# A hybrid decoder block on eight cores: x reloaded in four parts, two tiles' squares summed by TensorE, two groups of VectorE sums moved

## The edit

Four things. (1) x of tiles 2 and 3 is reloaded in two halves each, a half as soon as the four chunks in its place have been scaled; `dve_add` waits for its own half, and the first phase of the second pair of FFN1 runs its `w_out` products tile by tile. (2) For tiles 0 and 1 the mixer norm's squares are summed by TensorE (eight matmuls, three buffers) in place of GpSimd, VectorE and one matmul; tiles 2 and 3 stay. (3) The token sums of a second pair (`dve_hsum`, in both FFNs) come behind the products of gate and up of the first pair's last block (b = 10). (4) The weight sums of FFN2's blocks 0 and 1 come behind the addition of the last chunk of tile 2 after `w_o`.

```diff
-        XR = {t: dma(sp, f"x{t}_again") for t in (2, 3)}
+        XR = {t: [dma(sp, f"x{t}{i}_again") for i in range(2)] for t in (2, 3)}
...
             for t in range(2, NT):
-                yield lambda: XS[t - 2].has(0) and HN.has(("mix", t - 2, 7))
-                yield sp.wait_ge(HN["mix", t - 2, 7], XS[t - 2][0])
-                sp_move(x32[:, (t - 2) * 4096:(t - 1) * 4096], x_d[t], 1 << 21, 330e3, XR[t], 0)
+                for i in range(2):
+                    o, sl = (t - 2) * 4096 + i * 2048, slice(i * 2048, i * 2048 + 2048)
+                    yield lambda: XS[t - 2].has(0) and HN.has(("mix", t - 2, 4 * i + 3))
+                    yield sp.wait_ge(HN["mix", t - 2, 4 * i + 3], XS[t - 2][0])
+                    sp_move(x32[:, o:o + 2048], x_d[t][:, sl], 1 << 20, 330e3, XR[t][i], 0)
...
         def norm(tag, t, xap, xin, gcol, prio):
-            nsq_n[0] += 1 if tag == "mix" else KC
+            nsq_n[0] += 1 if tag == "mix" and t >= 2 else KC
             nrs_n[0] += 1
-            if tag == "mix":
+            if tag == "mix" and t >= 2:
                 spawn(act_mixsq(t, xap, xin), prio)
                 spawn(pool_mixsum(t), prio)
                 spawn(dve_mixsum(t, q), prio)
...
         def dve_wsum(q, k):
             yield lambda: n < 2 or n - 2 in ws_was
+            if q[0:2] == ("f2", 0) and q[2] < 2:
+                yield lambda: WOA.has((2, 7))
...
         def dve_hsum(tag, half):
             ready = [HN[tag, 2 * half + i, 7] for i in range(2)]
+            yield lambda: half == 0 or MUL.has(((tag, 0, 10), 11))
...
         def dve_add(tag, o, ph, t, c, xap):
-            x_there = XR[t][0] if tag == "f1" and t >= 2 else None
+            x_there = XR[t][c // 4][0] if tag == "f1" and t >= 2 else None
...
                     tcs = [(2 * half + ti, c) for ti in range(2) for c in range(8)]
-                    tcs.sort(key=lambda x: (x[1] // 4, x[0], x[1]))
+                    by_tile = (tag, half, ph) == ("f1", 1, 0)
+                    if not by_tile:
+                        tcs.sort(key=lambda x: (x[1] // 4, x[0], x[1]))
...
-                        if n == 7:
+                        if n == (11 if by_tile else 7):
                             w_give((tag, half, "b", ph, 0), PO[tag, ph, t, c])
```

More of the change, by code:

```diff
@@ L700, in sqf_added @@
         def sqf_added(i):
-            return SQS[i // 7, i % 7 + 1] if i % 7 < 6 else SQD["mix", i // 7]
+            return SQS[i // 7 + 2, i % 7 + 1] if i % 7 < 6 else SQD["mix", i // 7 + 2]
         def act_mixsq(t, xap, xin):
@@ L705, in act_mixsq @@
                 if k == 0:
-                    yield act.wait_ge(xin(k), SQD["mix", t - 1] if t else None, n=TT)
+                    yield act.wait_ge(xin(k), SQD["mix", t - 1] if t > 2 else None, n=TT)
                     ins = act.on(nc.scalar.activation(out=acc[:, :], in_=xap(k), func=AF.Square))
                 else:
-                    i = t * 7 + k - 1
+                    i = (t - 2) * 7 + k - 1
                     s = i % 2
@@ L722, in pool_mixsum @@
                                    RR[0, 0, 1] if (t, k) == (3, 1) else None, cost=1.42)
-                ins = nc.gpsimd.tensor_tensor(out=a, in0=a, in1=sqf[(t * 7 + k - 1) % 2][:, :], op=ALU.add)
+                ins = nc.gpsimd.tensor_tensor(out=a, in0=a, in1=sqf[((t - 2) * 7 + k - 1) % 2][:, :], op=ALU.add)
                 SQS.then_inc(ins, (t, k))
@@ L728, in dve_mixsum @@
             ins = dve.on(nc.vector.tensor_tensor(out=nsq[q % 3][:, :], in0=acc[:, :],
-                                                 in1=sqf[(t * 7 + 6) % 2][:, :], op=ALU.add))
+                                                 in1=sqf[((t - 2) * 7 + 6) % 2][:, :], op=ALU.add))
             SQD.then_inc(ins, ("mix", t))
```

## The computation

```python
def swiglu_ffn(h, w_in, w_out):
    gate, up = jnp.split(h @ w_in, 2, axis=-1)
    return (jax.nn.silu(gate) * up) @ w_out

x = x + 0.5 * swiglu_ffn(rms_norm(x, g_ffn1), w_ffn1_in, w_ffn1_out)      # D_FF = 2816
h = rms_norm(x, g_mix)
rq, rk, rv, rg, dq, dk, dv, mq, gates = split(h @ w_in)                   # 13312 columns
ret, dif, mo = retention(...), diff_attention(...), memory_attention(...)
gt = sigmoid(gates)
y = gt[0] * (ret @ w_br_ret) + gt[1] * (dif @ w_br_diff) + gt[2] * (mo @ w_br_mem)
x = x + y @ w_o
x = x + 0.5 * swiglu_ffn(rms_norm(x, g_ffn2), w_ffn2_in, w_ffn2_out)
```

## Where the time went without the edit

| | us |
|---|---|
| median time of 3 runs | 2363.21 |
| lowest of them | 2345.25 |
| profiled execution, its own time | 2362.22 |
| span of its slowest core (core 5) | 2361.2 |
| spans of cores 0 to 3 | 2333.1 to 2343.7 |
| spans of cores 4 to 7 | 2334.4 to 2361.2 |
| PE busy (12978 matmuls) | 2290.7 (97%) |
| DVE busy | 1425.5 (60%) |
| ACT busy | 1128.0 (48%) |
| POOL busy | 508.0 (22%) |

### One profiled run, no edit

One profiled execution on the slowest core, in us unless ns is written; L12 is line 12 of the kernel. 1 busy time (PEld: TensorE's weight loads), 2 busy tenths in 40 slices (PEclk: granted clock), 3 DMA queues, 4 the chain that ended last, 5 costly groups with the idle time before them and its releaser, 6 DMA issues.

```text
span 2361.2 us, 35411 instructions; the slowest of 8 cores (2333.1 to 2361.2 us)
## 1 busy us (share of the span) xinstructions
PE 2290.7 (97%) x12978; PEld 1089.4 (46%) x12978; DVE 1425.5 (60%) x2568; ACT 1128.0 (48%) x1951; POOL 508.0 (22%) x451
## 2 busy tenths in 40 slices
PE   8999989999999999999999999999999999999999
PEld 3444334444444444454444465555664444444444
DVE  5777967886555553111443476567765488768676
ACT  3343513247677675133631287779982242322222
POOL 0354825340000000000000111122100014544343
PEclk9999988889999999999999999999999999999999
DMA  9655664352523424144012300021024334437443
GB/s 230 111 86 77 145 140 76 63 139 35 87 47 68 72 44 93 19 85 76 1 36 36 54 11 11 10 47 30 13 48 110 99 50 84 88 67 158 86 76 98
DMA packets 91542, 171.57 MB, mean 73 GB/s; under 512 B 72176, under 2 KB 72560, under 8 KB 76144
## 3 DMA queue, kind: packets, MB, share of 16 engines
q0 software_dynamic: 15408, 110.11, 27.3%
q1 hardware_dynamic: 75968, 59.20, 9.5%
HBM read 245.83 MB, written 16.78 MB: 111 GB/s over the span
## 4 chain that ended last, share of the span: by engine, by line
PE 85%; DVE 6%; ACT 3%; issue 2%; DMA 2%; POOL 1%; SPq 0%; DVEq 0%; POOLq 0%
PE pw L882 17%; PE pw L994 12%; PE pw L1405 9%; PE pw L1354 7%; PE pw L1815 5%; PE pw L1179 5%; PE pw L1189 5%; PE pw L1198 4%; PE pw L1706 4%; PE pw L1755 3%; PE pw L1613 2%; PE pw L1682 2%; PE pw L1914 2%; DVE ct L799 2%; DMA x<-x 1%
## 5 line engine op out<-in xcount | busy, mean ns | idle before, releaser
L788 ACT ACTIVATE mt<-pw 128x512 f32<-128x512 f32 x252 | 145.6, 592 | 344.0 <-PE pw L882 343.2
L799 DVE TENSOR_TENSOR ct<-pw,mt 128x512 f32<-128x512 f32 x336 | 223.7, 685 | 141.2 <-PE pw L882 86.2
L809 POOL TENSOR_TENSOR mt<-mt 128x512 f32<-128x512 f32 x168 | 236.5, 1418 | 150.0 <-ACT mt L788 96.5
L1782 ACT ACTIVATE ET<-pw 128x1024 bf16<-128x1024 f32 x224 | 220.3, 1022 | 51.4 <-PE pw L1755 48.2
L1354 PE MATMUL pw<-hT,wbuf 128*128 128x512 bf16 x768 | 185.5, 379 | 0.0
L994 PE MATMUL pw<-uu,wbuf 128*128 128x512 bf16 x704 | 168.1, 400 | 10.4 <-DVE x L963 7.0
L816 ACT ACTIVATE ct<-ct 128x512 f32<-128x512 f32 x168 | 104.5, 629 | 151.9 <-DVE ct L799 151.5
L1815 PE MATMUL pw<-Vd,ET 128*128 128x129 bf16 x2176 | 169.2, 221 | 3.5 <-DVE dU L1833 1.3
L882 PE MATMUL pw<-hT,wbuf 128*128 128x512 bf16 x672 | 163.8, 389 | 6.2 <-DVE ct L799 5.9
L882 PE MATMUL pw<-hT,wsa 128*128 128x512 bf16 x672 | 164.6, 388 | 0.8 <-ACT mt L788 0.8
L882 PE MATMUL pw<-hsum,wbuf 128*128 128x512 bf16 x672 | 159.8, 390 | 3.8 <-DVE ct L799 3.6
(11 more groups left out here) (178 smaller groups left out, 3901.2 us busy)
## 6 DMA issues: line engine op xcount, KB each, us to landing
wbuf<-w_ffn_in POOLq DMA_DIRECT2D x43, 1024.0 KB, 9.0
wbuf<-w_in POOLq DMA_DIRECT2D x26, 1024.0 KB, 10.6
wbuf<-w_ffn_out POOLq DMA_DIRECT2D x16, 1024.0 KB, 8.7
xs<-x SPq DMA_DIRECT2D x4, 2048.0 KB, 12.4
wbuf<-w_ffn_out POOLq DMA_DIRECT2D x8, 768.0 KB, 7.4
x<-x SPq DMA_DIRECT2D x4, 1024.0 KB, 13.5
x<-x SPq DMA_DIRECT2D x2, 2048.0 KB, 13.6
wbuf<-w_br_ret POOLq DMA_DIRECT2D x4, 1024.0 KB, 9.7
```

The lines of the kernel that those rows point to most:

```text
L799: CA.then_inc(dve.on(nc.vector.tensor_tensor(out=ct[at][:, :], in0=bk(b), in1=mt[m][:, :], op=ALU.add)), (q, s, which))
L809: PD.then_inc(nc.gpsimd.tensor_tensor(out=mt[m][:, :], in0=mt[s * 3][:, :], in1=mt[m][:, :], op=ALU.subtract), (q, s, i))
L1782: ins = act.on(nc.scalar.activation(out=ET[e][:, :], in_=pw[w][:, :], func=AF.Exp, scale=0.125))
```

## Timing with the edit

New time over old: 0.9951, so close to no change.

| | before | after |
|---|---|---|
| median time, 20 runs each (us) | 2361.52 | 2342.4 |
| lowest (us) | 2343.51 | 2340.3 |
| ratio of the compared runs | 1 | 0.9951 (95%: 0.9928 to 0.9974) |
| compared runs at 2358 us and more | 11 of 17 | 2 of 15 |
| median of the compared runs below that (us) | 2345.2 | 2342.1 |

The comparison leaves out the executions in which a whole die was disturbed (3 of 20 before, 5 of 20 after), and all counts here are of those it keeps; with the others counted as held too, 14 of 20 before and 7 of 20 after would be.

What follows compares the result with a forecast made beforehand. TensorE, busy 97% of the span, was taken as the bound, leaving only its waits and own work to win. 13 - 3 - 3 gave about 7 us less, 0.3%; predicted 2350 us, range 2332 to 2368.

Steps and rivals of the forecast that it cites:

- nothing in the change decides that: Core 5's clock of 0.81 from 403 to 506 us: held to be undecided by the change, so the range covers both cases.
- the reload: FFN1's second pair: tile 3's x reloaded in halves, sooner; all 7.0 us of TensorE's wait for x expected to go.
- the weight sums of FFN2: Where FFN2 begins, VectorE made its weight sums first; most of a 2.9 us TensorE wait expected to go.
- the token sums: FFN1, passing from first to second pair: sums no longer delay the first pair's last u, a gain of 2.4 us.
- Squares: Mixer norm's squares on TensorE: 14 matmuls added at 0.22 us each, about 3 us.
- the 1.5 us wait that they save: TensorE's wait of 1.5 us before L737, expected to go.
- VectorE's full stretch: Second pair's first phase, VectorE busy 42.97 of 43 us: tile 1's scaling pulled into it returns perhaps 3 us.
- The way to a slower kernel: TensorE waits for squares and FFN2's delayed weight sums, some 12 us, all else given back: 2375 us; slower by over 2%: 0.02.

## Review

### Why the prediction was right in its size and partly wrong in its reasons

The forecast added up the waits that would go (13 us), took off 3 us for more matmuls and 3 us for a fuller VectorE, and came to about 7 us less, 0.3%. It named 2350 us, with a range for a time with and without a stretch of low clock on one pair of cores. Measured were 2342.4 us and a ratio of 0.9951 (0.9928 to 0.9974). The 2350 us is no result of the sum: 7 us off the median of 2363.2 gives 2356, off the lowest time of 2345.3 it gives 2338, and 2350 lies between. No compared run of the changed kernel lay there; 13 were at 2340.3 to 2342.7 us and two at 2358.6 and 2367.8.

**The main cause, which the forecast ruled out.** In the profile before, two cores were held at a clock of 0.81 from about 350 to 510 us; the forecast said that "nothing in the change decides that". Of the compared runs 11 of 17 of the kernel before were at 2358 us and more, where that stretch puts them, and 2 of 15 of the changed one. Below that the kernels differ by 3.1 us (2345.2 to 2342.1); of the 11.2 us between the means the other 8 are the smaller share of such runs. Measured again, the shares were 16 of 24 and 2 of 8, and with the reload in halves and the moved weight sums alone 0 of 7. So the kernel has a say in it, and those two parts were enough to make it rare there; the first weight sums of FFN2 stand between 1860 and 1900 us, far behind that stretch, which leaves the reload as the likelier of the two. On two further chips the kernel before showed no such run at all (0 of 15, 0 of 13). How the reload would do it stays open. TensorE's wait of 3.8 to 6.4 us for x, right ahead of the stretch in the trace, is one candidate, but not shown: put back for 2.1 us on the chip with the stretch, it gave it in 1 of 7 runs; put back at 5 to 12 us, it met a chip without it; and one execution of the changed kernel shows a pair of cores held (for longer) from 2003 us on with no such wait ahead.

**Right: the reload, with some luck in the size.** The forecast took all of the 7.0 us that TensorE waited for x. With the reload in halves and the output products tile by tile alone, the runs without the stretch were 6.8 us shorter (2344.4 to 2337.6 us), and the long wait went on all eight cores. The forecast had not counted the clock behind that wait: 0.50 for 3.4 or 6.8 us on each core before, by the clock records, which gives up 1.7 or 3.4 us more (an estimate, half of it), so that wait and half clock come to 6.6 to 9.8 us by core. With a wait of 5.0 to 11.9 us put back in a kernel without it, the kernel took 14.8 us more (2336.1 to 2351.0); the old wait was 3.8 to 6.4 us.

**Right: the weight sums of FFN2.** Most of 2.9 us was expected back behind `w_o`. With the weight sums moved as well as the reload, the wait there went from 3.2 to 0.5 us on core 0 (0.3 to 3.3 us on the eight cores, 0.4 to 0.5 after) and the time by 2.8 us, measured from one chip to another.

**Wrong: the token sums.** "The token sums no longer delay the first pair's last u: 2.4 us" was counted as gain. u, the last input of the first pair's output products, did come sooner, but the sums had filled time in which VectorE waits for GpSimd (2.8 us, now idle), and in one piece behind u they stand ahead of the additions to x that free TensorE's banks: a wait of 3.9 us in place of the 2.4, once in each FFN. With the token sums put back where they were and all else changed, the kernel took 2336.5 us in place of 2341.9: they cost 5.4 us, so the term had the wrong sign and was counted for one FFN only.

**Squares, and VectorE's full stretch.** 14 matmuls more were put at 3 us, less the 1.5 us wait that they save; the cost is 0.4 to 2 us (2336.5 with the squares on TensorE; 2334.8 and 2336.1 without, on two other chips, token sums as before in all). Of the 3 us that tile 1's earlier scaling was to cost in VectorE's full stretch the waits show nothing: from 250 to 330 us TensorE waited 8.0 us for these additions before and 5.8 to 9.1 after, by core. The way to a slower kernel, with TensorE waiting for squares and for the delayed weight sums, did not come: on no core did it wait for squares between 230 and 360 us, or for weight sums at FFN2's start.

**The sum in runs without the stretch:** 6.8 + 2.8 - 5.4, less 0.4 to 2 for the squares, is 2.2 to 3.8 us, against 2.9 to 3.1 measured. The forecast's 7 us of waits came out at less than half, mostly because of the token sums; that the total of 11.2 us fell into the range and on the side of a gain is in part luck, since 8 of them came from the rarer stretch, which the forecast had held to be out of the change's reach.

### What to carry to other kernels

Before work is moved off a path, look at what its engine does in the gap that it leaves: here the sums stood in idle time, and behind the next work they met the additions that free TensorE's banks. A transfer that lands late at a buffer's change of hands is worth splitting, and its price can be more than the wait in the table: behind one of 10.1 us the clock stood at 0.50 for another 10.2 us. And when the run times fall into two groups, compare the groups and their shares apart: the ratio of all runs compared mixed a 3 us change of work with an 8 us change of shares.

### What the runs showed of the hardware that was not expected

- Two neighbouring cores were held at a granted clock of 0.81, neither 1.2 nor 2.4 GHz, for 161.7 us while the other six ran the same products and were not held; 306 matmuls in 80 us for 364. Runs with such a stretch took some 16 us longer (medians 2361.6 and 2345.2 us), and its frequency differed by chip (16 of 24, 0 of 15, 0 of 13 runs of one kernel). In one execution a pair was held from 2003 us on, out of dense work at full clock.
- Behind each wait for x of 3.8 to 11.9 us TensorE ran at 0.50 (1.2 GHz), on all eight cores before and with the wait put back, for 3.4 to 13.7 us; behind one of 2.1 us three of eight cores did. Waits of 5.0 to 11.9 us cost the kernel 14.8 us, and the edit that made the 2.1 us cost 4.0.
